# Two attention mixers of a 1024-wide block: paired difference heads, token pairs over three banks, rotation in one piece, output blocks transposed early

## The edit

- Difference heads: two units' scores are issued together, pass by pass, their operands on different 32-row parts of the array (`beside=2`). The product then gives them a second bank for scores, bank 3, so that the pieces after the third use three banks.
- The last four pieces of the input product (`PAIRED`) go over all eight row blocks for token tiles 0 and 1, then again for tiles 2 and 3. All four weight tiles of a piece are held until the second half, and ACT copies out two banks in the middle.
- After the product, scores have three banks instead of four, transposes two as before, outputs two instead of one.
- The rotation is done in one call for all four token tiles; for the normed parts it moves from DVE to POOL, with temporary storage of its own. The part `s` gets four more steps until its transposes.
- Five of eight output blocks (fox and difference heads) are transposed and split while the last heads' attention runs; the other three inside the output product, before its third weight tile. They lie in another place.

```diff
--- before.py
+++ after.py
@@ 136 @@
         self.XNs = {kind: self.AR[:, at:at + 4096].rearrange("p (m d) -> p m d", m=4) for kind, at in (
-            ("ffn", 11264), ("even", 10240), ("odd", 16384), ("mix", 8192))}
+            ("ffn", 11264), ("even", 10240), ("odd", 16384), ("mix", 11264))}
         self.SC = self.AR[:, 20480:25088]
@@ 298 @@
             feed(q, M, y, 2 * kg if fine else 1)
+def feed_pairs(feed, q, M, middle=None):
+    for y in range(4):
+        if y == 2 and middle:
+            middle()
+        feed(q, M, -1, 4)
@@ 334 @@
-def pe_rows(q, M, n, tag, x, nk, w, ready, ring, freed, hold=1, fine=False):
+def pe_rows(q, M, n, tag, x, nk, w, ready, ring, freed, hold=1, fine=False, pairs=False):
     bs = [M.take(("acc", n, tag, m), ring.next(), freed(m)) for m in range(4)]
-    kg, order = held_groups(nk, w, hold)
+    kg, order = held_groups(nk, w, 8 if pairs else hold)
     for held in order:
@@ 349 @@
         turns = [(m, z) for m in range(4) for z in ks] if ends else [(m, z) for z in ks for m in range(4)]
+        if pairs:
+            turns = [(m, z) for two in (0, 2) for z in ks for m in (two, two + 1)]
         for i, (m, (k, y, t)) in enumerate(turns):
@@ 2146 @@
 COLUMN_OF = {"s": Q_SQ, "d": Q_DQ, "fq": Q_FQ, "fk": Q_FK}
-MORE = 4
+MORE = {"d": 4, "fq": 4, "fk": 4, "s": 8}
 SQUARES = {"d": 0, "fq": 1, "fk": 0, "s": 1}
@@ 2169 @@
         self.T4 = [A[:, at + 11 * S + i * 256:at + 11 * S + (i + 1) * 256] for i in range(4)]
+        self.T4p = [M.SP[:, i * 256:(i + 1) * 256] for i in range(4)]
         self.KDI, self.KDS = (x.rearrange("p (c d) -> p c d", c=4) for x in (blocks[13], X[:, 2560:3072]))
@@ 2191 @@
         d0 = 4 * Q_N + DQ * S
+        self.YO = [[PJr[:, :, at + f * P:at + (f + 1) * P] for f in range(8)] for at in (0, 1024)]
         self.OF, self.OD, self.OS = (x.rearrange("p (m d) -> p m d", m=4) for x in (
@@ 2240 @@
                 rr = 32 * (x % 4)
-                d.append(dict(i=i, group=g, slot=x, chosen=None, add=None, needs=[("d", n)], beside=1, wide=128 if x < 6 else 64,
+                d.append(dict(i=i, group=g, slot=x, chosen=None, add=None, needs=[("d", n)], beside=2, wide=128 if x < 6 else 64,
                               q=self.q3(DQ + x // 4, rr, 32, i), k=self.k3(DK + x // 4, rr, 32), mask=caus,
@@ 2251 @@
                 rr = 64 * (h % 2)
-                f.append(dict(i=i, group=4 + g, slot=h, chosen=None, needs=[("product", n), ("gates", n), ("fq", n), ("fk", n)], then=None, beside=2, wide=128 if h < 5 else 64,
+                f.append(dict(i=i, group=4 + g, slot=h, chosen=None, needs=[("product", n), ("gates", n), ("fq", n), ("fk", n)], then=dict(pe=lambda q: q.along(turned_first(q, M, self, n), "turned", n),
+                                        act=lambda q: q.along(split_first(mix_hi, q, M, self, n), "turned", n),
+                                        dve=lambda q: q.along(split_first(mix_lo, q, M, self, n), "turned", n))
+                              if h == 5 and i == 0 else None, beside=2, wide=128 if h < 5 else 64,
                               add=(self.sel6[:, h:h + 1].broadcast_to((P, P)), self.c3, ("c3", n)),
@@ 2287 @@
-def rope_dve(q, M, X, n, off, nh, dh, c):
+def rope(q, M, X, n, name, off, nh, dh, temps):
     kr = K_R64 if dh == 64 else K_R32
-    cs, sn = (M.kc(kr + y * 4 * hf + c * hf, hf).unsqueeze(1).broadcast_to((P, nh, hf)) for y in range(2))
-    v = X.PJ[:, c, off:off + nh * dh].rearrange("p (h d) -> p h d", d=dh)
-    x1, x2 = v[:, :, 0:hf], v[:, :, hf:2 * hf]
-    tv = [x[:, 0:nh * hf].rearrange("p (h d) -> p h d", d=hf) for x in X.T4]
-    r = q.ropes
-    q.ropes += 1
-    if r:
-        q.wait_ge("rope", r - 1)
+    cs, sn = (M.kc(kr + y * 4 * hf, 4 * hf).rearrange("p (c f) -> p c f", c=4).unsqueeze(2).broadcast_to((P, 4, nh, hf))
+              for y in range(2))
+    v = X.PJ[:, :, off:off + nh * dh].rearrange("p c (h d) -> p c h d", d=dh)
+    x1, x2 = v[:, :, :, 0:hf], v[:, :, :, hf:2 * hf]
+    tv = [x[:, 0:4 * nh * hf].rearrange("p (c h d) -> p c h d", c=4, d=hf) for x in temps]
     e.tensor_tensor(tv[0], x1, cs, ALU.mult)
     e.tensor_tensor(tv[2], x2, cs, ALU.mult)
-    e.tensor_tensor(tv[3], x1, sn, ALU.mult).then_inc(*q.up("rope", r, "products"))
-    q.wait_ge("rope", r, "products")
+    e.tensor_tensor(tv[3], x1, sn, ALU.mult).then_inc(*q.up(name, n, off, "products"))
+    q.wait_ge(name, n, off, "products")
     e.tensor_tensor(x1, tv[0], tv[1], ALU.subtract)
-    e.tensor_tensor(x2, tv[2], tv[3], ALU.add).then_inc(*q.up("rope", r))
-    return r
+    e.tensor_tensor(x2, tv[2], tv[3], ALU.add).then_inc(*q.up(name, n, off))
+    q.wait_ge(name, n, off)
@@ 2372 @@
     yield
-    for c in range(4 + MORE):
+    for c in range(4 + MORE[name]):
         yield
@@ 2398 @@
     q.wait_ge("pt", n, name, "rec")
-    for c in range(4 + MORE):
+    for c in range(4 + MORE[name]):
         yield
         for c in range(4):
-            q.wait_ge("pt_w", n, name, c)
-            r = rope_dve(q, M, X, n, off, nh, dh, c)
-            if name == "s":
-                q.wait_ge("rope", r)
-                for k in (0, 64):
-                    ins = e.tensor_copy(X.KDS[:, c, k:k + 64], X.PJ[:, c, Q_SK:Q_SK + 64])
-                ins.then_inc(*q.up("pt", n, name, "roped", c))
-            else:
-                q.wait_ge("rope", r)
-                q.same("pt", n, name, "roped", c, of=("rope", r))
             yield
@@ 2434 @@
         ins.then_inc(*q.up("pt_w", n, name, c))
+    if roped:
+        q.wait_ge("pt_w", n, name, 3)
+        rope(q, M, X, n, "rope_g", off, nh, dh, X.T4p)
+        if name == "s":
+            for k in (0, 64):
+                ins = q.e.tensor_copy(X.KDS[:, :, k:k + 64], X.PJ[:, :, Q_SK:Q_SK + 64])
+            ins.then_inc(*q.up("pt_r", n, name))
+        else:
+            q.same("pt_r", n, name, of=("rope_g", n, off))
     yield
     off, nh, dh, o, ws, roped, blocks = PARTS[name]
-    for _ in range(11 + MORE):
+    for _ in range(11 + MORE[name]):
         yield
             yield
-    yield from turns_pe(q, M, X, n, blocks, [("pt", n, name, "roped", 3) if roped else ("pt_w", n, name, 3)], ring)
+    yield from turns_pe(q, M, X, n, blocks, [("pt_r", n, name) if roped else ("pt_w", n, name, 3)], ring)
@@ 2518 @@
     b3 = lambda x: x.rearrange("p (c s) -> p c s", s=P)
-    for c in range(4):
-        q.wait_ge("pj", n, Q_IQ, c)
-        r = rope_dve(q, M, X, n, Q_IQ, 5, 64, c)
-        q.wait_ge("rope", r)
-        for k in (0, 64):
-            ins = e.tensor_copy(X.KDI[:, c, k:k + 64], X.PJ[:, c, Q_IK:Q_IK + 64])
-        ins.then_inc(*q.up("ix_k", n, c))
+    q.wait_ge("pj", n, Q_IQ, 3)
+    rope(q, M, X, n, "rope", Q_IQ, 5, 64, X.T4)
+    for k in (0, 64):
+        ins = e.tensor_copy(X.KDI[:, :, k:k + 64], X.PJ[:, :, Q_IK:Q_IK + 64])
+    ins.then_inc(*q.up("ix_k", n, 3))
     e.tensor_scalar(X.I3, X.PJ[:, :, Q_IW:Q_IW + 4], 0.5, None, ALU.mult).then_inc(*q.up("ix", n, "w"))
@@ 2644 @@
+def turned_first(q, M, X, n):
+    yield
+    for f in range(5):
+        pe_turn(q, M, n, "o_tp", X.out, lambda m: (("at_done", n, 7), ("o_n", n, m)), [(f, 7)], lambda f: ("o_lo", n, f))
+        yield
+        yield
+def turned_last(q, M, X, n):
+    yield
+    yield
+    pe_turn(q, M, n, "o_tp", X.out, lambda m: (("at_done", n, 11),), [(5, 2), (6, 3), (7, 6)], lambda f: ("o_lo", n, f))
+def mix_hi(q, M, X, n, f):
+    q.wait_ge("o_tp", n, f)
+    q.e.copy(X.YO[0][f], heads(M.ps("o_tp", n, f)[:, :])).then_inc(*q.up("o_hi", n, f))
+def mix_lo(q, M, X, n, f):
+    q.wait_ge("o_hi", n, f)
+    q.e.tensor_tensor(X.YO[1][f], heads(M.ps("o_tp", n, f)[:, :]), X.YO[0][f].bitcast(F32),
+                      ALU.subtract).then_inc(*q.up("o_lo", n, f))
+def split_first(split, q, M, X, n):
+    yield
+    for f in range(5):
+        split(q, M, X, n, f)
+        yield
+        yield
+def split_last(split, q, M, X, n):
+    yield
+    yield
+    for f in (5, 6, 7):
+        split(q, M, X, n, f)
+PAIRED = (Q_FV, Q_FQ, Q_FK, Q_SQ)
 ENDS = {Q_IQ: ("index",), Q_DV: ("d",), Q_FV: ("gates",), Q_FQ: ("fq",), Q_FK: ("fk",), Q_SQ: ("s",)}
@@ 2655 @@
         else:
-            pe_rows(q, M, n, ("pj", c0), M.XF, 8, w, xr, ring, lambda m: ("pj", n, c0, m), fine=True)
+            pe_rows(q, M, n, ("pj", c0), M.XF, 8, w, xr, ring, lambda m: ("pj", n, c0, m), fine=True,
+                    pairs=c0 in PAIRED)
         for name in ENDS.get(c0, ()):
         if c0 == Q_DV:
+            ring.items, rs.items = [0, 1, 2], [4, 3]
             q.along(at_pe(q, M, n, X.units(M, n), X.bufs, rs, rt, ro), "attention", n, pace=0.5)
-    rs.items, rt.items, ro.items = [4, 0, 1, 2], [5, 3], [6]
+    for ring, banks in ((rs, (0, 1, 4)), (rt, (3, 5)), (ro, (2, 6))):
+        ring.items, ring.n = banks, 0
     q.ended.add(("product", n))
     q.finish()
-    pe_turn(q, M, n, "o_tp", X.out, lambda m: (("o_n", n, m), ("at_done", n, 11)), [(f, f) for f in range(8)],
-            lambda f: ("o_lo", n, f))
```

(36 more changed lines are left out.)

## What the kernel has to compute

```
h = rms_norm(x, attn_norm); proj = h @ w_in          # 1024 -> 2762
# fox: 6 heads of 64
fq, fk = rms_norm per head
o_fox  = softmax(fq fk^T / 8 + c_t - c_s, causal) fv  # c: running sum of log sigmoid
# difference: 4 heads, each two maps of 32
dq, dk = rope(rms_norm per map)
o_diff = rms_norm((softmax(q1 k1^T) - lam * softmax(q2 k2^T)) dv)
# chosen keys: 6 heads of 64, one shared key and value head
iq, ik = rope(...);  score = sum_h w_h relu(iq_h ik^T);  keep the 256 best causal keys
sq, sk = rope(rms_norm per head)
o_dsa  = softmax(sq sk^T / 8 over the kept keys) sv
x = x + concat(o_fox, o_diff, o_dsa) @ w_out          # 1024 -> 1024
# rope turns the first quarter of each head by an angle that depends on the token
```

## Baseline

| | before |
|---|---|
| median of 3 runs | 3794.84 us (3794.22 to 3795.34) |
| profiled execution, time | 3793.89 us |
| profiled execution, span | 3792.1 us |
| PE busy | 3646.2 us (96%) |
| PEld busy | 3061.2 us (81%) |
| DVE busy | 1674.1 us (44%) |
| ACT busy | 1402.9 us (37%) |
| POOL busy | 284.7 us (8%) |
| mean granted clock of TensorE, 1 is full | 0.983 |
| PE's share of the chain that ended last | 82% (DVE 10%, ACT 5%) |

### Profiler output for the unedited kernel

The page is one execution under the profiler, slowest core; times in us unless marked ns, Lnnn a source line. Parts: engine busy times, 40 slices in busy tenths (PEclk is TensorE's granted clock), DMA queues, the critical chain, the costliest instruction groups (busy, mean ns, idle before and its releaser), DMA issues.

```text
span 3792.1 us, 45091 instructions
## 1 busy us (share of the span) xinstructions
PE 3646.2 (96%) x18716; PEld 3061.2 (81%) x18716; DVE 1674.1 (44%) x2901; ACT 1402.9 (37%) x2457; POOL 284.7 (8%) x250
## 2 busy tenths in 40 slices
PE   7999998999999999999899999898999998899999
PEld 6888878888888888878788887777888877678887
DVE  3332456543324333655743324765433247644332
ACT  3322464343224223435542324445423144443221
POOL 0000003300000000005600000110000001200000
PEclk9999999999999999999999999989999999799999
DMA  4332311033323333331133332210333322003332
GB/s 136 95 100 89 93 55 45 18 95 95 100 89 106 95 98 95 86 86 44 45 95 96 99 95 75 63 34 3 93 96 99 93 70 61 20 23 98 97 95 89
DMA packets 235978, 299.29 MB, mean 79 GB/s; under 512 B 10240, under 2 KB 180352, under 8 KB 235776
## 3 DMA queue, kind: packets, MB, share of 16 engines
q1 hardware_dynamic: 235632, 295.71, 26.1%
q10 hardware_dynamic: 144, 0.72, 0.1%
HBM read 294.29 MB, written 2.10 MB: 78 GB/s over the span
## 4 chain that ended last, share of the span: by engine, by line
PE 82%; DVE 10%; ACT 5%; POOL 1%; issue 1%; DMA 0%; SPq 0%; DVEq 0%; ACTq 0%; POOLq 0%
PE ps L326 13%; PE ps L328 13%; PE ps L327 13%; PE ps L362 6%; PE ps L364 6%; PE ps L363 6%; PE ps L594 3%; PE ps L592 3%; PE ps L593 3%; PE ps L909 2%; PE ps L1184 2%; PE ps L874 2%; PE ps L895 1%; PE ps L656 1%; PE ps L658 1%
## 5 line engine op out<-in xcount | busy, mean ns | idle before, releaser
L326 PE MATMUL ps<-r_X,r_WS 128*128 128x512 f32 x2208 | 863.3, 391 | 5.3 <-DVE f_AR L810 2.3
L279 DVE TENSOR_TENSOR r_WS<-f_W,r_WS 128x1024 fp32r<-128x1024 f32 (+2 forms) x561 | 654.5, 1206 | 476.8 <-ACT r_WS L270 476.8
L328 PE MATMUL ps<-r_X,r_WS 128*128 128x512 f32 x2208 | 859.6, 389 | 0.0
L327 PE MATMUL ps<-r_X,r_WS 128*128 128x512 f32 x2208 | 859.2, 389 | 0.0
L270 ACT CAST r_WS<-f_W 128x1024 fp32r<-128x1024 f32 (+2 forms) x561 | 549.1, 1027 | 391.1 <-DMA f_W<-in_ffn_w_down 203.9
L326 PEld LDWEIGHTS ps<-r_X,r_WS 128*128 128x128 f32 x2208 | 414.6, 188 | 90.7 <-DVE f_AR L810 3.1
L328 PEld LDWEIGHTS ps<-r_X,r_WS 128*128 128x128 f32 x2208 | 414.4, 188 | 87.0
L327 PEld LDWEIGHTS ps<-r_X,r_WS 128*128 128x128 f32 x2208 | 414.7, 188 | 84.8
L737 DVE TENSOR_TENSOR f_AR<-ps,f_AR 128x512 f32<-128x512 f32 x132 | 91.3, 691 | 801.7 <-PE ps L328 760.4
L724 ACT CAST r_AR<-f_AR 128x512 fp32r<-128x512 f32 x132 | 81.9, 621 | 801.6 <-DVE f_AR L737 801.6
L362 PE MATMUL ps<-r_WS,r_AR 128*128 128x512 f32 x688 | 268.5, 390 | 4.2 <-DVE r_AR L2719 2.9
(11 more groups left out here) (361 smaller groups left out, 5022.9 us busy)
## 6 DMA issues: line engine op xcount, KB each, us to landing
f_W<-in_ffn_w_gate SPq DMA_DIRECT2D x88, 512.0 KB, 3.8
f_W<-in_ffn_w_up SPq DMA_DIRECT2D x88, 512.0 KB, 3.7
f_W<-in_ffn_w_down SPq DMA_DIRECT2D x88, 512.0 KB, 3.7
f_W<-in_w_gate_up SPq DMA_DIRECT2D x88, 512.0 KB, 3.5
f_W<-in_w_down SPq DMA_DIRECT2D x44, 512.0 KB, 3.8
f_W<-in_odd_w_in SPq DMA_DIRECT2D x40, 512.0 KB, 3.7
f_W<-in_even_w_in SPq DMA_DIRECT2D x24, 512.0 KB, 3.7
f_W<-in_w_in SPq DMA_DIRECT2D x20, 512.0 KB, 3.7
```

Of the source, the lines that this page charges most:

```text
L279: q.e.tensor_tensor(l, M.raw_of(t), h.bitcast(F32), ALU.subtract).then_inc(*q.up("w_lo", t))
L326: q.e.matmul(bank, wh[:, k - k0, js], x[0][:, k, :], start=(k == 0), stop=False)
L327: q.e.matmul(bank, wh[:, k - k0, js], x[1][:, k, :], start=False, stop=False)
L328: mm = q.e.matmul(bank, wl[:, k - k0, js], x[0][:, k, :], start=False, stop=(k == nk - 1))
```

## Expected

PE, 96% busy, was taken to bound the kernel. Per mixer, waits -11, PE work -7, clock -4 and added costs +5 gave -17, -34 in all, 3761 us, taken as 3765 because hiding moved work needs gaps; range 3742 to 3787.

## Timing with the edit

Run time went down by 0.69%.

The changed kernel took 3768.37 us (median of 4 runs, 3767.29 to 3769.82), 26.6 us less than the kernel before beside it (3794.93 us); the ratio is 0.9931, 95% interval 0.9918 to 0.9945. The forecast was 3765 us, range 3742 to 3787.

What follows compares the result with a forecast made beforehand.

Steps and rivals of the forecast that it cites:

- Pairing of the scores: Difference heads' scores in each mixer: issuing two heads together saves about 0.22 us a head, 32 heads, -7 us a mixer.
- The clock: Stretch after the 4.6 us wait, at 1.2 GHz: if the wait goes, part of the clock may return, -4 us a mixer.
- The output bank: PE's 6.4 us of waits for DVE's scaling of the difference heads: second output bank removes most, -5 us a mixer.
- Output blocks early: End of each mixer: the 1.5 us wait for first split blocks goes, PE no longer stands in transposes alone, -3 us.
- Rotation: PE's waits before transposes, each mixer: part s's 2.0 us removed by later transposes, part d's 7.0 cut by only 1.
- The added costs: Last four product pieces: late ACT copies stall PE at each half; tail scores have three banks, pairs take two; +5 us a mixer.
- The slow case: ACT copies late at eight half points a mixer, 3 us each, POOL's rotation delays part d 5 us: 3805 us; slower 0.06.

## Afterwards

### Why the prediction was right, and which terms were not

The time, 3768.4 us, fell near the forecast of 3765, but from terms that are mis-sized in both directions; that it came so near is in part luck.

The gain of 26.5 us has two main causes: the rotation in one call and on POOL takes waits from TensorE, 13.7 us, and the pairing of the difference heads' scores takes work from it, 20 us, for banks that cost 12.9. The change can be built up in four kernels that were all timed (busy and idle are PE's, of one execution each; idle is span less busy):

| step | us | difference | busy | idle |
|---|---|---|---|---|
| kernel before | 3794.9 | | | |
| rotation in one call, POOL for the normed parts, four more steps before part s | 3781.1 | -13.7 | +0.4 | -12.4 |
| with output blocks early and, after the product, two output banks and three score banks | 3775.4 | -5.7 | -2.4 | -5.9 |
| with the last pieces of the product over three banks, token tiles by pairs, a second bank for scores | 3788.3 | +12.9 | +3.9 | +9.9 |
| with the difference heads' scores by two (the whole change) | 3768.4 | -20.0 | -32.5 | +14.7 |

The second step, 5.7 us, is hardly above the noise between two kernels. The pairing with its banks is worth 7 us net on top of the other parts. Put on the kernel before alone it brought 2.6 us, which the times do not resolve (3792.3 us, ratio 0.9984 to 1.0002).

Do the two parts lean on each other? Undoing the rotation in the changed kernel, together with the four steps, cost 19 us, where it had brought 14 alone. But the 5 us between are about as large as the noise, so this is not shown. Nor did the earlier rotation let TensorE keep the work that the pairing saves: on the kernel before the pairing and its banks saved 24.8 us of busy time and gave back 22.4 as idle time; on the kernel that had the rotation, the early blocks and the output banks they saved 28.6 and gave back 24.6. What differs is that the rotation, which left busy time alone in the kernel before, lowers it by 8.1 us where the pairs are in place, and that only with both was the granted clock after the first product as high as 0.83; it was 0.77 and 0.79 in the two kernels with pairs and DVE's rotation, 0.74 to 0.77 in the three with single heads and POOL's. That fits a gain through the clock, which one execution of each kernel does not prove.

**Pairing of the scores, forecast 7 us saved a mixer.** The mechanism was right and the size too small. The forecast priced every head at 256 columns and full clock, at 0.22 us saved. Half the heads are wider, at 512 columns one head's three passes took 0.95 us and two heads' six took 0.97, and many of the narrow ones ran at the lower clock, where an overlap saves more. These instructions' busy time fell from 27.7 to 12.8 us in the first mixer and from 27.8 to 13.2 in the second. PE's busy time as a whole fell by 32.5 us, and 14.7 us of it came back as waits. In the first mixer those for the low halves of transposed queries and keys grew from 3.8 to 9.0 us, and those for a pair's mask and maximum from 3.4 to 6.4. The time fell by 20 us, against 14 forecast for two mixers. The Trainium skill, "TensorE: Matmul & The Clock Gate", section "Why this matters for your kernels", says that small products on separate row groups run at the same time and that the gain is this overlap, not a shorter product; the pair of rows 0.95 and 0.97 agrees.

**The clock, forecast 4 us a mixer back.** The forecast tied the low clock to one wait of 4.6 us. That wait stayed (4.9 us), and the granted clock of the 80 us after the first product rose all the same, from 0.72 to 0.83. Over the whole mixer the rise was only from 0.93 to 0.95 in the first and none to two digits in the second. From the clocks of 5 us stretches in both mixers one can estimate the time at the lower level: 109 us before, 89 after, which is worth at most 10 us. The size of the term may thus be right; its reason was not. The clock is a small part of what the pairing saves: halving the scores' 27.7 and 27.8 us by overlap alone makes 27.7 us of the 32.5, and the other 5 are all that is left for the clock and everything else.

**The output bank, forecast 5 us a mixer.** This step failed. The second bank is given only when the product has ended, at about 2515 us in the first mixer; the group that waits took its bank with its first score, at 2512.2 us. In the trace before, DVE stands idle for 2.1 us until ACT's square root for part s, behind a load of its table, and only then comes to the scaling for which PE waits. Putting one bank back cost 4.6 us in all, not 10, and that is at the edge of the noise.

**Output blocks early, forecast 3 us a mixer.** Also too large: with all eight transposed at the end the kernel took 3768.7 us against 3768.4. From 2600 to 2700 us PE's waits were 3.0 us with early blocks and 3.5 with late ones. The early transposes have waits of their own, 1.2 us for DVE's low halves of the blocks before them, in place of 2.1 us at the start of the output product.

**Rotation, forecast 3 us a mixer.** Too small by more than half: 13.7 us in all. The forecast looked at the waits before the transposes of the two normed parts and took 1 and 2 us. It gave no price to the index heads, whose rotation became one call too, nor to the DVE work that stood behind all these operations: PE's wait for the index heads' copies fell from 3.0 to 1.3 us, that for the forget gates from 1.8 to 0.6. In the trace before, DVE's 24 small operations for part d ended at 2418.2 us with weight halves and key searches between them, five of them stretched to 0.67 to 0.98 us; with the rotation alone added, POOL's six larger ones, of 0.62 to 0.77 us each, ended at 2417.5 us. Part d itself is thus hardly earlier, as the forecast had it; what stood behind it on DVE is. How much of the 13.7 us is the single call and how much the move to POOL was not separated.

The stretching can be seen in the kernel before. Timeline of DVE, the same product of 64 columns while POOL works and after it:

```profile
2408.25 0.70 DVE L2302 TENSOR_TENSOR f_AR<-f_AR,f_KC 128x64 f32<-128x64 f32 x1
...
2415.59 0.21 DVE L2302 TENSOR_TENSOR f_AR<-f_AR,f_KC 128x64 f32<-128x64 f32 x1
```

The Trainium skill, "SBUF — State Buffer", section "Who interferes with whom", says that a DVE instruction with two inputs in SBUF contends with a GpSimd instruction that reads SBUF, since they share a read interface; 0.70 against 0.21 us agrees.

**The added costs, forecast 5 us a mixer.** 12.9 us in all for the three-bank product, measured with single heads. The forecast named the mechanism, a late ACT copy at each half, and that wait did grow (0.8 to 4.2 us in the first mixer); but waits for DVE's low halves and its scaling grew with it (2.3 to 3.8 and 3.6 to 4.9 us). What three banks do that is not ACT's copies, such as the different order of work on DVE, was not isolated.

**More steps before part s.** With POOL's rotation they do nothing: with four fewer the kernel took 3767.9 us.

**The slow case.** The forecast's slow case put 29 us a mixer (eight late copies of 3 us, and 5 before part d) against 22 of gains and named 3805 us; these prices give 3809. Neither came: in the changed kernel the waits for ACT's copies were 2.6 and 3.1 us in the two mixers, and the wait before part d fell.

### What to carry to other kernels

Work saved on the busiest engine is not time saved: compare busy time and span less busy time separately. Here 32.5 us of work came off TensorE with the pairs, and 14.7 of them came back as waits for the engines that feed it. A wait names the instruction that released it, not all that stood before it on its engine; when work is taken off an in-order engine, look also at the waits for whatever comes behind. A cost and a benefit that come as one package (banks given up, heads paired) need to be timed apart, since here 20 us were bought with 13. And read the clock over the whole stage: a stretch at a fixed place can gain what the stretch before it lost.

### What the runs showed that was not expected

The granted clock of the 80 us after the first product did not follow the one long wait. With POOL's rotation and a wait of 4.9 us at the same place it was 0.74 with single heads and 0.83 with pairs. Pairs alone did not raise it so far either: with pairs and DVE's rotation, and again 4.9 us of wait, it was 0.77. And three passes by one 32-row head took 0.95 us where six by two heads took 0.97.
